# A two-layer attention trunk on eight cores: chunk 0 in two token halves, one chunk's modulation on TensorE, halo products late, modulation blocks moved, output weights in pairs

## The chip, the cores and the metric

The kernel runs on the 8 cores of one Trainium2 chip, each with TensorE (PE), VectorE (DVE), ScalarE (ACT), GpSimd (POOL), SyncE (SP, which here only issues DMAs) and 16 DMA engines. The cores don't talk to each other. The metric is the time on the device of the slowest core, in microseconds; the median over three executions is given. PE works at 1.2 or 2.4 GHz, as the chip grants; a granted clock of 1.00 in a row is 2.4 GHz, 0.50 is 1.2 GHz.

## The reference

One sequence of 1024 tokens of width 1024 goes through two layers, all in fp32. Every core gives one tile of 128 tokens of the output.

```python
# layer 0
shift, scale, gate = split(silu(c) @ a_ada_w + a_ada_b, 3)        # adaLN: one vector c
u = rms_norm(x, g) * (1 + scale) + shift
q, k, v, z = split(u @ a_w_in, 4)                                 # 8 heads, q and k in 2 sub-heads of 64
a = softmax(q1 k1') - lam * softmax(q2 k2')                       # causal, ALiBi, QK-normed
h = x + gate * ((rms_norm(a @ v) * silu(z)) @ a_w_out)
k_s, v_s = split((rms_norm(h) * (1 + kv_scale) + kv_shift) @ w_kv, 2)
# layer 1
u = rms_norm(h, g) * (1 + scale) + shift
q, z = split(u @ b_w_in, 2)                                       # 16 heads, window of 128, shared k_s, v_s
h = h + gate * ((window_attention_with_sinks(q, k_s, v_s) * silu(z)) @ b_w_out)
```

## The kernel before, in words

**Work of a core.** A core projects all 8 tiles of 128 tokens to keys and values, but only two tiles to queries: its own (t = 0) and its left neighbour, the halo (t = 1), whose layer-0 output layer 1's window needs. Its tokens are ordered so that these two come first.

**Precision by splitting.** Each fp32 operand of the large products is split into a high part, which ACT makes by a copy (`split_high`, L930; `u_hi`, L1069), and a low part, the difference, which DVE or POOL makes (`split_low`, L380; `low_rows`, L374). A product is then three matmuls: L553, L554 and L555.

**Units.** The weights come in chunks of 128x512 (256 KB), eight to a unit; chunk k is chunk k % 8 of unit k // 8. Units 0 to 7 are the input projections of the heads, units 8 and 9 hold the 16 chunks of layer 0's output product, and units 10 to 15 layer 1, loaded as pairs of chunks (`load_wb`). Chunks land in `raw` (4 slots), go to `w_hi` and `w_lo` (11 slots), and a load waits until the low half of the chunk four before it is made (`w_ready`, as `raw`'s slot is then free). POOL makes the low halves of even chunks, DVE mostly those of odd ones. SP issues all loads from one list, in order: a wait in it holds everything behind.

**Opening.** Eight x tiles are loaded, normed and turned on PE (L672); `X_GROUPS` says which tiles share a norm's chain (ACT squares L1024 and seeds, DVE variance and Newton steps, `x_diag` L1436). Even tiles are copied out by DVE (L1446), odd ones by ACT (L1036), and a turn waits for the copy of the tile two before it. Then chunk d of unit 0 needs two sums of the modulation: DVE multiplies a block of 128x1024 of `ada_w` with silu(c) and adds up (`modulation`, L1314; `first_block`), makes the scale (L1326), a weight half and the low rows. PE fills the wait with 26 products that nobody reads (`keep_clock`, L649), so that it is not idle, and then goes chunk by chunk through all eight token tiles (`project(0, i, (c,))`).

**Units 1 to 7.** While PE projects unit u, head h = u - 1 is scored (L604, L605), masked and maximised on DVE (L1384), exponentiated on ACT (L982), combined on DVE (`combine`, L1393 to L1401; it also waits for ACT's sums), turned (L612) and multiplied with the values (L621). The order on each engine is written out by hand. PE's order in a unit from 2 on ends with `project(u, 6)`, `turn_keys(2u)`, `project(u, 7)`; the next begins with `scores(h, 0, 0)` and `project(u, 0)`, which needs chunk after chunk of the new unit. DVE's ends with `keys_low(2u)` and `split_low(8u + 11)`. ACT's ends with the high halves of chunks 8u + 11 to 8u + 14; then come `copy_out(u, 7)`, squares, and chunk 8u + 15.

**Modulation blocks.** The 48 later blocks of `ada_w` (512 KB each) are computed on DVE, 7 in a unit from unit 1 on (`ADA_UNIT`, `later_modulation(u, i)`, the block's index is 7(u - 1) + i), through two buffers `adabuf`: load k waits until block k - 2 is computed (`ada_done`). In SP's list blocks (u + 1, 0) and (u + 1, 1) stand behind the load of chunk 8u + 12 and ahead of 8u + 13 to 8u + 15.

**The end of layer 0.** In unit 8 PE interleaves the last head with the output products (`out_a(t, half, heads)`); ACT makes the high halves of chunks 72 to 74 ahead of `keys_high(15)`, which `scores(7, 0, 1)` needs. Behind the last weighing come five products of the halo's second half, the gate as rows (L737), the turn of head 7's result (L629), and, when its split is there (`oT_lo`, L1421), head 7's products of both tiles. DVE gates the sums (L1609) and adds x (L1614), ACT squares them (L1179), the rows are turned (L792) and layer 1's products start (`project_b`, L801).

## Time and profile before

| | |
|---|---|
| median of 3 runs | 471.14 us (470.58 to 473.06) |
| the profiled execution, its own time | 472.5 us |
| its span on the slowest core (core 4) | 470.7 us |
| spans of the cores | 464.4 to 470.7 us |
| PE busy | 440.1 us, 93% |
| DVE, ACT, POOL busy | 342.7, 254.7, 90.1 us |

All views are of core 4. Times of rows count from the start of its span. A row of the timeline gives start, duration, engine, line, operation, tiles and count, and in brackets how long the engine had been idle and what released it. Matmuls are pipelined, so the distance of their starts is what they cost, not their duration. "issue" is a release that the profile can't name.

### The profile page before, as it was taken

Reading aid. Unit: us, or ns where it says so; the run is one execution under the profiler, and the core shown is the slowest. Engines: PE = TensorE matmul, PEld = TensorE weight load, DVE = VectorE, ACT = ScalarE, POOL = GpSimd, SP = SyncE. Lnnn points to the kernel's source line nnn. Section 1 sums busy time; section 2 is a strip of 40 time slices with the busy share of each in tenths; the row PEclk is TensorE's granted clock in tenths of the full one; section 3 lists DMA queues with packets and bytes.
Section 4 is the critical chain, followed back from the end, with each engine's and each line's share of the span. In section 5 each row is a group of like instructions: output and inputs, shape, how many; then the busy total and the mean of one; then the engine's idle time right before and its main releaser. Section 6 shows DMA issues by size and latency. Waiting matters only on the chain.

```text
span 470.7 us, 7699 instructions; the slowest of 8 cores (464.4 to 470.7 us)
## 1 busy us (share of the span) xinstructions
PE 440.1 (93%) x2768; PEld 376.4 (80%) x2768; DVE 342.7 (73%) x731; ACT 254.7 (54%) x596; POOL 90.1 (19%) x86
## 2 busy tenths in 40 slices
PE   5899899979999999899999999999997799999996
PEld 4787788879899799689979979988996587474762
DVE  2599978898897888779788789888955727233542
ACT  5776666645465475446646555564664535423740
POOL 0000044043023104202401320330240820000110
PEclk9999999998999999989999999999999999999999
DMA  8999961544535553542464354165126519991001
GB/s 227 320 325 325 302 177 45 167 171 133 145 104 156 163 173 103 150 151 91 158 186 151 131 153 157 61 224 170 47 69 212 185 44 301 316 362 45 0 1 45
DMA packets 28198, 75.86 MB, mean 161 GB/s; under 512 B 3072, under 2 KB 3328, under 8 KB 27904
## 3 DMA queue, kind: packets, MB, share of 16 engines
q1 hardware_dynamic: 28160, 75.37, 50.9%
q8 instruction: 22, 0.36, 0.3%
q14 instruction: 16, 0.13, 0.1%
HBM read 74.84 MB, written 0.52 MB: 160 GB/s over the span
## 4 chain that ended last, share of the span: by engine, by line
PE 62%; DVE 21%; ACT 7%; DMA 6%; issue 3%; SPq 0%; DVEq 0%; ACTq 0%
PE ps L553 10%; PE ps L555 10%; PE ps L554 10%; PE ps L801 9%; PE ps L621 5%; DVE w_lo L380 5%; DMA raw<-w_all 4%; PE ps L612 3%; DVE ada L1314 3%; PE ps L604 2%; PE ps L605 2%; DMA x_row<-x_rows 2%; PE ps L672 2%; DVE u_lo L374 2%; PE ps L873 2%
## 5 line engine op out<-in xcount | busy, mean ns | idle before, releaser
L553 PE MATMUL ps<-w_hi,u_hi 128*128 128x256 f32 (+1 forms) x512 | 163.8, 320 | 5.4 <-DVE u_lo L374 3.2
L555 PE MATMUL ps<-w_hi,u_lo 128*128 128x256 f32 (+1 forms) x512 | 159.4, 311 | 0.0
L554 PE MATMUL ps<-w_lo,u_hi 128*128 128x256 f32 (+1 forms) x512 | 159.4, 311 | 0.0
L553 PEld LDWEIGHTS ps<-w_hi,u_hi 128*128 128x128 f32 x512 | 98.1, 192 | 14.3 <-DVE w_lo L380 4.4
L554 PEld LDWEIGHTS ps<-w_lo,u_hi 128*128 128x128 f32 x512 | 98.3, 192 | 5.2
L555 PEld LDWEIGHTS ps<-w_hi,u_lo 128*128 128x128 f32 x512 | 98.1, 192 | 5.4
L1314 DVE CUSTOM_DVE_ANT_0 adabuf<-adabuf,c_silu,prm 128x1024 f32<-128x1024 f32 x52 | 81.8, 1577 | 0.0
L380 POOL TENSOR_TENSOR w_lo<-raw,w_hi 128x512 fp32r<-128x512 f32 x35 | 49.4, 1413 | 79.7 <-ACT w_hi L930 68.7
L930 ACT ACTIVATE w_hi<-raw 128x512 fp32r<-128x512 f32 x76 | 46.2, 625 | 21.5 <-DMA raw<-w_all 21.4
L982 ACT ACTIVATE e<-e,negm 128x1024 f32<-128x1024 f32 (+1 forms) x31 | 33.8, 1094 | 32.7 <-DVE negm L1384 32.7
L380 DVE TENSOR_TENSOR w_lo<-raw,w_hi 128x512 fp32r<-128x512 f32 x41 | 38.3, 937 | 4.7 <-ACT w_hi L930 4.5
L948 ACT ACTIVATE st<-ps 128x256 f32<-128x256 f32 x64 | 24.2, 387 | 30.6 <-PE ps L555 30.4
L621 PE MATMUL ps<-st,aT 128*128 128x128 f32 x240 | 29.9, 278 | 0.0
L621 PEld LDWEIGHTS ps<-st,aT 128*128 128x128 f32 x240 | 28.8, 195 | 0.3 <-ACT aT L989 0.2
L604 PE MATMUL ps<-kk,qst 128*128 128x512 f32 (+1 forms) x64 | 26.3, 410 | 2.8 <-issue 2.3
L1384 DVE CUSTOM_DVE_ANT_0 e<-ps,bias,negm 128x512 f32<-128x512 f32 x31 | 22.1, 748 | 5.9 <-PE ps L605 5.8
L605 PE MATMUL ps<-kk,qst 128*128 128x512 f32 (+1 forms) x64 | 24.8, 388 | 0.0
L1384 DVE CUSTOM_DVE_ANT_0 e<-ps,bias 128x512 f32<-128x512 f32 (+1 forms) x31 | 18.7, 624 | 5.0 <-PE ps L605 3.6
L1368 DVE TENSOR_TENSOR kk<-ps,kk 64x512 fp32r<-64x512 f32 x16 | 10.9, 684 | 15.3 <-ACT kk L975 15.2
L612 PE MATMUL ps<-ident,e 128*128 128x128 f32 x120 | 15.8, 273 | 6.0 <-DVE e L1401 6.0
L1401 DVE SCALAR_TENSOR_TENSOR e<-e,ratio 128x1024 f32<-128x1024 f32 (+1 forms) x15 | 19.2, 1281 | 0.5
L504 POOL TENSOR_SCALAR ez<-ez 128x256 f32<-128x256 f32 x8 | 3.2, 399 | 84.0 <-ACT st L948 84.0
(205 smaller groups left out, 703.6 us busy)
## 6 DMA issues: line engine op xcount, KB each, us to landing
adabuf<-ada_w SPq DMA_DIRECT2D x52, 512.0 KB, 3.9
raw<-w_all SPq DMA_DIRECT2D x76, 256.0 KB, 3.5
ada<-ada_w SPq DMA_DIRECT2D x12, 512.0 KB, 13.2
wb_ring<-w_b SPq DMA_DIRECT2D x12, 512.0 KB, 13.3
x_row<-x_rows SPq DMA_DIRECT2D x8, 512.0 KB, 9.7
raw<-w_b SPq DMA_DIRECT2D x4, 512.0 KB, 8.5
wb_u<-w_b SPq DMA_DIRECT2D x4, 512.0 KB, 9.8
wb_late<-w_b SPq DMA_DIRECT2D x4, 512.0 KB, 10.1
```

The lines of the kernel that those rows point to most:

```text
L380: eng.tensor_tensor(w_lo[:, w_slot(k), :], raw_chunk(k), w_hi[:, w_slot(k), :].bitcast(F32), ALU.subtract).then_inc(w_low[k % 2], 1)
L553: pe.matmul(o, s_hi, w_hi[:, s, t], start=start, stop=False)
L554: pe.matmul(o, s_hi, w_lo[:, s, t], start=False, stop=False)
L555: return pe.matmul(o, s_lo, w_hi[:, s, t], start=False, stop=stop)
L604: pe.matmul(o, qst[:, 0, 2 * t + s, :], kk[:, s, lo:hi], start=True, stop=False)
L605: mm = pe.matmul(o, qst[:, 1, 2 * t + s, :], kk[:, s, lo:hi], start=False, stop=True)
L621: mm = pe.matmul(ps[:, B_OUT, t * P:(t + 1) * P], aT[:, j * P:(j + 1) * P], st[:, V0 + NT * (h % 2) + j, :], start=(j == t), stop=(j == NT ...
L801: mm = pe.matmul(ps[:, bank, :], rows[:, c, :], wb_chunk(n), start=(c == 0), stop=(c == KD - 1))
L930: act.activation(w_hi[:, w_slot(k), :], raw_chunk(k), ACT.Copy).then_inc(w_high[k % 2], 1)
L982: act.activation(e, e, ACT.Exp, scale=-1.0, bias=negm[:, t, s:s + 1], accum_out=lsum[:, t, s:s + 1]).then_inc(exped, 1)
L1314: dve.tensor_tensor_reduce(weights, weights, c_silu[:, :], 1.0, prm[:, C_ADAB + j:C_ADAB + j + 1], ALU.mult, ALU.add, mod[:, j:j + 1]).the ...
L1384: dve.tensor_tensor_reduce(e, ps[:, B_SCORE + s, lo - FW * c:hi - FW * c], bias[:, t, lo:hi], -1.0, negm[:, t, 2 + s:3 + s] if c else HUGE ...
```

## The change

- Unit 0: chunk 0's rows are made in two halves of 512 tokens (`first_rows` on ACT, `first_low` on DVE), PE starts on the first four token tiles with the first; its two modulation blocks are computed among the turns of x. Chunk 1's two blocks are laid out anew by the host and multiplied on PE with one column of silu(c) each, 16 products into bank 5, in the place of the 26 filler products; DVE adds the bias (`second_blocks`). `u_low` counts one more, as chunk 0 gives two.
- Modulation blocks: unit 1 keeps two, units 2 to 6 have eight, unit 7 the rest (`ada_block`). Block (u, 7) stands at the end of DVE's unit, behind `split_low(8u + 11)`. In SP's list its load stands behind chunk 8u + 12, and block (u + 1, 1) between chunks 8u + 13 and 8u + 14.
- Chunks 72 to 79 are loaded as four pairs into `raw_out`, free memory of u_hi once the last projection is done; ahead of x rows, distances, two pairs of layer 1 and `w_kv`. POOL makes its four low halves ahead of the bias tables, ACT chunk 74's high half behind `keys_high(15)`.
- End of layer 0: the halo's products of heads 4 to 6 move behind head 7's products of the own tile, those of head 7 behind the first row turn; the gate's rows and the turn of head 7's result come before the rest of the halo's. On DVE and ACT the halo's gating, squares and roots come behind the first rows of layer 1. Filler falls from 14 and 4 products to 8.

```diff
 def load_ada(u, i):
-    k = ADA_UNIT * (u - 1) + i
+    k = ada_block(u, i)                      # i if u == 1 else 2 + 8 * (u - 2) + i
...
-            for u in range(1, A_HEADS + 1):
+            for u in range(1, A_HEADS):
                 k = 8 * (u + 1)
                 for c in range(4):
                     load_w(k + c)
                 if u == 1:
-                    load_ada(1, 2)
-                    load_ada(1, 3)
                     load_w(k + 4)
-                    load_ada(1, 4)
                     load_w(k + 5)
-                    load_ada(1, 5)
-                    load_ada(1, 6)
                     load_w(k + 6)
                     for i in range(2):
                         load_ada(2, i)
-                elif u < A_HEADS:
-                    for i in range(2, ADA_UNIT):
+                else:
+                    for i in range(2, ADA_UNIT - 1):
                         load_ada(u, i)
                     load_w(k + 4)
-                    for i in range(2):
-                        load_ada(u + 1, i)
...
+                    load_ada(u, ADA_UNIT - 1)
+                    if u + 1 < A_HEADS:
+                        load_ada(u + 1, 0)
+                    load_w(k + 5)
+                    if u + 1 < A_HEADS:
+                        load_ada(u + 1, 1)
+                for c in range(7 if u == 1 else 6, 8):
                     load_w(k + c)
+            sp.wait_ge(proj, A_HEADS * NT)
+            for m in range(KD // 2):
+                k = OUT_PAIRED + 2 * m
+                arrived(sp, OUT_PAIRED - RAW + m)
+                sp.dma_start(raw_out[:, 2 * m:2 * m + 2, :], w_all[k:k + 2].rearrange("c p n -> p c n")).then_inc(w_loaded[m], 16)
...
# VectorE, end of a unit
                 keys_low(2 * u)
                 split_low(dve, k + 11)
+                later_modulation(u, 7)
...
# TensorE, opening
+            for j in (2, 3):
+                pe.wait_ge(ada0_loaded[j], 16)
+                for c in range(KD):
+                    mm = pe.matmul(ps[:, 5, j - 2:j - 1], ada0_in[1][:, j - 2, c * P:(c + 1) * P], csil[:, c:c + 1],
+                                   start=(c == 0), stop=(c == KD - 1))
+            mm.then_inc(mod_turned, 1)
             open_bank(4)
-            keep_clock(5, 26)
...
# VectorE, opening
             x_roots(3)
-            x_variance(4)
-            x_out(4)
-            x_roots(4)
-            x_variance(5)
-            x_roots(5)
             dve.wait_ge(s_silu, 2)
             first_block(0)
+            x_variance(4)
+            x_roots(4)
+            x_out(4)
+            x_variance(5)
+            first_block(1)
+            x_roots(5)
+            first_scale(0)
             x_out(6)
...
+            first_low(0)
+            split_low(dve, 0)
+            first_block(4)
+            second_blocks()
+            first_scale(1)
+            first_low(1)
+            split_low(dve, 1)
+            first_block(5)
+            first_scale(2)
+            split_low(dve, 2)
+            low_rows(dve, 1)
...
# TensorE, end of layer 0
             weigh(h, 1)
-            out_a(1, 1, range(2, h))
-
             pe.wait_ge(gate_cols, 1)
-            gate_as_rows(range(0, 4))
+            gate_as_rows(range(KD)).then_inc(gate_rows, 1)
             turn_out(h)
-            gate_as_rows(range(4, KD)).then_inc(gate_rows, 1)
+            out_a(1, 1, range(2, 4))
             pe.wait_ge(o_split, A_HEADS)
-            for t in range(2):
-                for half in range(2):
-                    out_a(t, half, (h,)).then_inc(y_mm, 1)
+            for half in range(2):
+                out_a(0, half, (h,)).then_inc(y_mm, 1)
+            out_a(1, 1, range(4, h))
...
-            keep_clock(3, 14)
+            keep_clock(3, 8)
             turn_rows(0)
-            keep_clock(3, 4)
-            pe.wait_ge(y_gated, 4)
+            for half in range(2):
+                out_a(1, half, (h,)).then_inc(y_mm, 1)
+            pe.wait_ge(y_gated, 2)
```

## Rows read from the trace of the kernel before

**Rows 1.** The page's head and its groups of ACT's high halves.

```profile
span 470.7 us, 7699 instructions; the slowest of 8 cores (464.4 to 470.7 us)
PE 440.1 (93%) x2768; PEld 376.4 (80%) x2768; DVE 342.7 (73%) x731; ACT 254.7 (54%) x596; POOL 90.1 (19%) x86
...
L930 ACT ACTIVATE w_hi<-raw 128x512 fp32r<-128x512 f32 x76 | 46.2, 625 | 21.5 <-DMA raw<-w_all 21.4
```

**Rows 2.** Waits of PE: for what, total us, times, longest.

```profile
PE ps L553 <- DVE u_lo L374: 3.2, 7, 0.5
...
PE ps L604 <- issue: 2.3, 1, 2.3
PE ps L553 <- DVE w_lo L380: 2.0, 1, 2.0
```

**Rows 3.** Windows (two of three at half clock): stretch, length, busy time by engine, granted clock, DMA share, GB/s.

```profile
107.00:110.40 3.40, 3.40 (x18) 3.40 (x18) 2.06 (x5) 3.36 (x8) 0.40 (x1) 0.50 0.45 154
...
363.00:366.40 3.40, 3.27 (x8) 2.63 (x9) 2.39 (x6) 0.39 (x1) 2.03 (x3) 0.50 0.05 17
```

**Rows 4.** Chain of waits, opening: start, us, what.

```profile
21.75 1.22 DVE x_in L1446
...
27.68 1.02 ACT x_in L1036
...
33.16 1.14 DVE u_lo L374
34.30 1.20 DVE ada L1314
...
37.50 1.14 DVE u_lo L374
```

**Rows 5.** Landing of the first modulation block, issued at 6.0 us.

```profile
DMA to landing us min/median/max: 14.8/14.8/14.8
```

**Rows 6.** Chain of waits: the x turns and the 64-column fp32 products.

```profile
14.84 2.07 PE ps L672 x16
...
437.25 1.73 PE ps L873 x16
```

**Rows 7.** Timeline of unit 1: DVE's second combination, PE behind it.

```profile
102.98 1.32 DVE L1394 SCALAR_TENSOR_TENSOR l0e<-lsum 128x1 f32<-128x1 f32 x1
...
105.68 0.98 PE L612 MATMUL ps<-ident,e 128*128 128x128 f32 x7 [3.08 <-DVE e L1401]
```

**Rows 8.** Timeline of the border of units 6 and 7: DVE, POOL, PE.

```profile
311.18 1.63 DVE L380 TENSOR_TENSOR w_lo<-raw,w_hi 128x512 fp32r<-128x512 f32 x1
...
313.37 1.30 POOL L380 TENSOR_TENSOR w_lo<-raw,w_hi 128x512 fp32r<-128x512 f32 x1 [1.12 <-ACT w_hi L930]
...
316.33 0.39 PE L553 MATMUL ps<-w_hi,u_hi 128*128 128x512 f32 x1
```

**Rows 9.** SP's loads 62 to 64; landings of weight loads at 309.75, 147.53, 98.57.

```profile
309.75 3.88 SPq L393 DMA_DIRECT2D raw<-w_all  x3
...
DMA to landing us min/median/max: 2.9/2.9/2.9
...
DMA to landing us min/median/max: 4.6/4.6/4.6
...
DMA to landing us min/median/max: 5.0/5.0/5.0
```

**Rows 10.** Timeline of unit 8: ACT waits for chunk 73; PE's scores.

```profile
358.62 0.63 ACT L930 ACTIVATE w_hi<-raw 128x512 fp32r<-128x512 f32 x1 [2.52 <-DMA raw<-w_all]
...
363.13 0.76 PE L604 MATMUL ps<-kk,qst 128*128 128x512 f32 x1 [2.31 <-issue]
```

**Rows 11.** Timeline of the end of layer 0: head 7's result on DVE and PE.

```profile
384.83 0.61 DVE L1416 SCALAR_TENSOR_TENSOR ob<-ps,o_rs,zs 128x128 f32<-128x128 f32 x2
...
386.88 0.38 PE L629 MATMUL ps<-ident,ob 128*128 128x128 f32 x2
...
388.34 0.50 PE L553 MATMUL ps<-w_hi,oT_hi 128*128 128x512 f32 x1 [0.65 <-DVE oT_lo L1421]
```

110 lines of the change are left out of this document (68 added, 42 removed).

## The prediction, made before the changed kernel was run

> **What bounds the kernel now.** I read the page's head first: TensorE (PE) is busy 93% of a span of 470.7 us [rows 1]. So an edit pays only where PE idles, and the second view is the waits of PE. Its largest entries are 6.0 us for combined scores from VectorE (DVE; two waits, one in unit 1, one in unit 8), 3.2 us in seven pieces of 0.5 for token rows in unit 0, 2.3 us ahead of scores in unit 8, and 2.0 us for one low half of a weight chunk [rows 2]. Third come the timelines at those places, and then at a place where PE does not wait: the border between two heads, where it only just gets its weights. I read the granted clock last, by windows: it stood at half, 1.2 of 2.4 GHz, in 3.4 us from 107.0, again from 199.1, and from 363.0 (the first and the last of three in [rows 3]), each of them just behind an idle stretch of PE, of 3.1, 2.0 and 2.3 us.
>
> **Opening (unit 0).** The seven 0.5 us pieces say that DVE sets the pace: per chunk it does two modulation dots of 1.20, a scale, a low half of weights and the low rows of 1.14, and the low rows of chunks 0 and 1 start 4.34 us apart [rows 4]. PE needs some 3.8 of each 4.34. The change takes chunk 1's two dots (2.4 us) off DVE, brings chunk 0's forward among the x turns, and replaces the clock filler on PE (26 products) by 16 one-column products.
> What I get by walking the queues: dot 0 now stands ahead of the variance of x tile 6, and its block lands at 6.0 + 14.8 = 20.8 [rows 5], just when DVE arrives there; so it pushes the seeds and roots of tile 6 by 1.2 us, the copy of tile 4 behind them ends at 24.7 instead of 23.0 [rows 4], and the turn of tile 6 needs that copy's bank. The turn of tile 7 then ends at about 29.0 instead of 27.7. Only behind it come the one-column products. Their price isn't in the trace. The nearest row is the 64-column fp32 products of layer 1: 16 instructions in 1.73 us, 0.108 each [rows 6]. The x turns show two instructions for one fp32 product (16 for 8, 2.07 us, 0.129 each [rows 6]), so 16 products are 32 instructions: 3.5 us, bounds 1.7 (16 instructions) and 4.1 (32 at 0.129). At 3.5 the sums are ready at 32.6, and DVE, which has reached them at 30.9, waits 1.7. From there it needs scale, half of chunk 0's low rows, a weight half, one dot, a scale, a weight half (3.7 us) and the low rows of chunk 1 (1.14): ready at 37.6 against 38.64. Gain 1.0; at the bounds 2.7 and 0.5. Chunk 0 in halves gains nothing by itself, as PE is at its products until 32.6; the seven later chunks keep 4.34 us each, so the 1.0 arrives whole at the end of unit 0.
> The Trainium skill (TensorE: Matmul & The Clock Gate, LDWEIGHTS) states that a load of the stationary operand takes its columns over 1.2, in ns. By it a one-column product costs the load of 128 columns, 107 ns, and the estimate would be 3.4 us; no row here has one column.
>
> **Unit 1.** It has lost five of seven dots. Three of them stood ahead of places where PE waits: 0.76 us ahead of the key turn at 83.35 and 0.36 at 88.12 go, and two dots go in front of the second combination. The 3.08 us of idle ahead of 105.68 stays nearly whole, though: that combination also waits for ScalarE's exponentials, which follow PE's scores, and for GpSimd, which halves the bias in the same 2.87 us (a 128x1 operation beside it took 1.32 us, and PE waited 3.08 [rows 7]). I get the combination at 104.3 instead of 105.6: gain 1.4, between 1.0 and 3.1 (all the idle).
>
> **Borders of units 2 to 7: the step that decides.** The five dots taken from unit 1 go to units 2 to 6, one each, as block (u,7), the last thing DVE does in a unit, behind the low half of chunk 8u+11. DVE's 1.2 us more per unit is covered by its idle time (it is busy 73% [rows 1]). What is not covered is SP. Blocks use two buffers, so the load of block (u+1,1) waits until (u,7) has been computed (before: until (u,6), far earlier), and in SP's order this load now stands ahead of weight loads 8u+14 and 8u+15. SP issues in order, so both weights wait for a dot that they have nothing to do with.
> In numbers, at the border of units 6 and 7. The low half of chunk 59 ends at T = 312.81 (311.18 + 1.63); load 63 waited for just that, and load 62 was issued at 309.75 and landed 2.9 later [rows 8, 9]. Its low half, on GpSimd, ran 313.37 to 314.67, and PE used it at 316.33 [rows 8]; chunk 63 came just in time, 0.7 later. After: the dot ends at T + 1.2 = 314.05, the block's load goes out, 62 at about 314.45 (4.7 late), 63 at 314.85 (2.0 late). The landing is bounded by 2.9 (alone) and 5.0 (0.37 us behind a block load, at 98.57); I take 4.6, of a load behind two block loads inside a unit [rows 9]. Then 62 lands at 319.05, ScalarE's copy takes 0.63 [rows 1], GpSimd 1.30: ready 320.98, and PE waits 4.65 us for it. Chunk 63 lands later still; ScalarE has copy-outs and squares ahead of it that were blocked behind 62, so it comes about as late. Bounds 3.0 and 5.1 us; I take 4.7. PE gets nothing of it back, as PE has no other wait of note inside units 2 to 7 [rows 2]. There are five such borders (u = 2 to 6): 23.5 us, less the 2.0 that PE already waited at one [rows 2], 21.5.
> The clock on top: of the four idle stretches of 2.0 us or more three were followed by 3.4 us at half clock. The price of one is half of 3.4, 1.7 us, as PE was busy through most of it [rows 3]. Five stretches by 3/4 by 1.7 is 6.4, less the 1.7 already paid at 199: 4.7 (bounds 0 and 6.8).
> The Trainium skill (DMA: Bandwidth & Descriptors, Queues, rings and completion order) states that each DMA engine takes one issuer's descriptors in ring order. By it the two weights can't overtake the block's 512 KB; at the page's 358 GB/s per core (its Bandwidth section) that is an estimated 1.5 us more than a lone load and a stall of 4.5 instead of 4.7. The 5.0 of [rows 9] points the same way.
>
> **Unit 8 and the halo.** Chunks 72 to 79 now come as four pairs into free memory, waiting for the last projection (PE, about 350.5) instead of for a slot each. Before, ScalarE sat 2.52 us for chunk 73 and more for 74, with the key copy queued behind; PE's scores at 363.13 had idled 2.31 [rows 10]. After, the first pair is issued at 352.3 and lands near 356, the key copy stands behind 73 alone and starts when PE has turned the keys (357.9): gain 2.3, at worst 1.0 if the pair lands 1.3 later. SP: x rows, the distances, two layer-1 pairs and the KV weights move behind the pairs; distances land near 364 as before, since the same 3 MB are ahead. GpSimd's four low halves now precede its 16 bias tables, and finish earlier; the tables end long before layer 1's maxima. The combinations of this unit still run beside them, so I leave the second 2.9 us wait.
> Then the output of head 7: the turn of its result stood at 386.9 behind five products of the other half; now DVE's result (385.4) decides. From turn to split it took 1.46, so the split is there at 386.9 and PE, with two products in between, ready at 387.05 instead of 388.34 [rows 11]: gain 1.3. The halo's products of head 7 now stand between the first row turn and the first layer-1 product: six matmuls of 0.23, 1.4 us of PE, where filler of four products and a wait for DVE filled 1.3: -0.1. Net 1.2. Tile 1's rows have 7 us of project_b as cover. The risk is two PE gaps of some 1.6 us (filler cut from 14 to 8).
>
> **Sum**, against the profiled execution (472.5 us, span 470.7): + 21.5 + 4.7 - 1.0 - 1.4 - 2.3 - 1.2 = + 20.3, so 492.8; the median of the runs is 1.4 below the profiled one: 491.4, say 491. With every bound at its kind end: 13.0 + 0 - 2.7 - 3.1 - 2.3 - 1.3 = + 3.6, 474.7 on the scale of the median; at its bad end: 23.5 + 6.8 - 0.5 - 1.0 - 1.0 - 0 = + 27.8, 499.
>
> **Rivals.** (1) Faster: the borders cost nothing and the rest stands, 471.1 - 5.9 = 465. Place: SP at the load of block (u+1,1). It decides for faster if load 62 goes out by 316.33 - 1.30 - 0.63 - 2.9 = 311.5, 2.6 us before I have it. For: DVE idles in every unit and PE's need lies 3.5 behind T. Against: T itself follows PE's key turn, so nothing moves the dot forward. (2) The border costs only what chunk 63's own 2 us delay makes it (chunk 62 hidden because GpSimd and PE lie otherwise than read): 5 x 2.0 - 2.0 with no loss of clock, - 5.9: 473. For: only 1.7 us of slack of chunk 62 are uncertain. Against: the same 4.7 us of delay. (3) The one-column products let the clock fall at the opening: 3.4 us at half, 1.7 more, minus what PE's 0.5 of slack per chunk returns; under 1.7 on top of my forecast. For: filler is removed. Against: PE has no gap there.
>
> **Numbers.** Forecast 0.82 (own range 480 to 500), rival 1 0.08, rival 2 0.08, something beyond 500 0.02. Range 479 to 500, which leaves out rival 1 and most of rival 2. With 0.5% (2.4 us) as what can be told from no change: faster 0.08 (rival 1), same 0.06 (most of rival 2), slower 0.86.
>
> **What would show it.** Right: five waits of PE of 3 to 5 us for w_lo inside the first token tile of units 3 to 7, load 8u+14 issued 0.4 behind a block load; half clock behind most; units of 43 to 46 us; DVE waits near 31 for PE; no wait ahead of scores (h,0,1) in unit 8. Wrong: load 8u+14 issued before the dot ends, or PE waits under 2 us at these borders.

## The result, and the profile after

The changed kernel takes 495.11 us (median of 4 runs, 494.33 to 527.79) against 471.04 us for the kernel before (4 runs on the same chip, 470.58 to 473.06). The ratio is 1.0497, with a 95% interval of 1.0456 to 1.0537: slower by 5%, or 23 to 24 us. The forecast was 491.0 in a range of 479 to 500. In some executions the cores of one die, or of both, run at a lower clock: such runs are left out of all ratios here, though not of the medians (x8 has no other, and so no ratio), and such cores of the profiles too (what is left is called undisturbed).

The page of the changed kernel, for its slowest core, core 3 (first row: span; then busy time of PE; the granted clock in 40 slices; the costliest group of products: form, count, busy, mean ns, idle before it and what ended it):

```profile
span 493.5 us, 7618 instructions; the slowest of 8 cores (484.0 to 493.5 us)
...
PE 446.5 (90%) x2728; PEld 379.5 (77%) x2728; DVE 337.1 (68%) x729; ACT 254.5 (52%) x598; POOL 86.5 (18%) x86
...
PEclk9989999989999799799989999998999889999999
...
L575 PE MATMUL ps<-w_hi,u_hi 128*128 128x256 f32 (+1 forms) x512 | 168.0, 328 | 22.7 <-POOL w_lo L398 19.5
```

Against [rows 1] the span is 22.8 us longer, and PE, 93% busy before, is 90% busy. The clock row (a slice is 12.3 us) is below nine in slices 14, 17, 21 and 28, where four of the five borders lie, and at the opening, in unit 1 and in unit 8 besides. The waits of PE name the place (for what; total us, times, longest):

```profile
PE ps L575 <- POOL w_lo L398: 19.5, 5, 4.3
...
PE ps L634 <- DVE e L1446: 4.4, 2, 2.3
...
PE ps L614 <- DVE st L1402: 2.0, 1, 2.0
```

Of [rows 2] the 6.0 us for combined scores are 4.4 and the 2.3 us ahead of scores are gone; the 2.0 us for a low half has become five waits of 3.5 to 4.3. Over the eight cores the 40 waits of this kind take 3.0 to 5.8 us, their median is 3.2. The timeline of the last of the five, the border of units 6 and 7 ([rows 8, 9] of before), DVE, SP, ACT, POOL and PE in turn:

```profile
329.52 1.64 DVE L398 TENSOR_TENSOR w_lo<-raw,w_hi 128x512 fp32r<-128x512 f32 x1
331.08 1.27 DVE L1355 CUSTOM_DVE_ANT_0 adabuf<-adabuf,c_silu,prm 128x1024 f32<-128x1024 f32 x1
...
332.39 0.33 SPq L438 DMA_DIRECT2D adabuf<-ada_w  x1
332.76 6.74 SPq L411 DMA_DIRECT2D raw<-w_all  x5
...
337.17 0.63 ACT L958 ACTIVATE w_hi<-raw 128x512 fp32r<-128x512 f32 x1 [7.41 <-DMA raw<-w_all]
...
337.88 1.26 POOL L398 TENSOR_TENSOR w_lo<-raw,w_hi 128x512 fp32r<-128x512 f32 x1 [7.27 <-ACT w_hi L958]
...
339.19 0.63 PE L575 MATMUL ps<-w_hi,u_hi 128*128 128x512 f32 x1 [3.85 <-POOL w_lo L398]
339.62 0.63 PE L576 MATMUL ps<-w_lo,u_hi 128*128 128x512 f32 x1
340.05 0.63 PE L577 MATMUL ps<-w_hi,u_lo 128*128 128x512 f32 x1
```

Read it from the bottom: PE waited 3.85 us for POOL, POOL for ACT, ACT 7.41 us for a weight chunk, and that chunk left SP at 332.76, 0.37 behind the load of block (7,1), which left the moment the dot of (6,7) ended (331.08 + 1.27). PE's products behind the wait take 0.63 us each where [rows 8] had 0.39, and start 0.43 apart, so the clock has fallen. Windows behind the first and the last of the five waits say so too (stretch, length, busy time by engine, granted clock, DMA share, GB/s):

```profile
159.40:162.80 3.40, 3.40 (x10) 2.55 (x11) 3.26 (x8) 1.05 (x6) 0.00 (x0) 0.50 0.44 137
339.20:342.60 3.40, 3.40 (x10) 2.38 (x11) 3.26 (x8) 1.08 (x6) 0.00 (x0) 0.53 0.52 151
```

On each of the eight cores every one of the five borders is followed by a stretch at 0.50, of 3.4 us or, in 11 of the 40 cases, all of them at the first two borders, of 6.8 us.

The table splits the time by marks of PE: the start of the first scores, the first weighing product of head n (wn; for head 7 the first of its second half), the first product of layer 1, the end. It is worked out from the timelines of PE on all undisturbed cores (median over them of each stage), in us:

```
kernel                     first   to head 0  unit 1  units 2-6  unit 8    end of    layer 1   span,
                           scores  weighed    (w0-w1) (w1-w6)    (w6-w7)   layer 0             median core
before                     84.3    15.0       36.2    195.6      45.7      16.1      73.3      467.0
the changed kernel         82.5    15.0       35.0    223.3      44.0      15.2      72.9      488.5
x1 loads first             82.7    15.0       35.2    197.7      43.9      15.2      72.9      463.1
x2 blocks alone            84.2    15.0       34.9    225.3      45.9      16.1      73.3      494.7
x3 filler, 28              82.6    15.0       35.1    227.2      44.4      15.2      72.9      493.0
x4 dot early               82.8    15.0       35.1    204.0      44.2      15.2      73.1      470.8
x5 filler, 15              82.4    15.0       35.0    216.7      44.2      15.2      72.9      482.6
x6 = x1, old opening       83.8    15.0       34.9    197.4      43.9      15.2      72.9      462.9
x7 = x1, unit 8 order      82.2    15.0       34.9    196.7      42.8      15.2      73.2      460.3
x8 = x1, filler, opening   83.5    15.0       35.2    196.9      44.0      15.2      72.9      463.7
x10 = x1, old halo         82.9    15.0       35.0    196.9      44.0      16.1      73.0      463.9
x11 = x1, old blocks       83.0    15.0       36.2    194.6      44.1      15.2      73.4      461.8
x9 combined                83.2    15.0       35.9    195.0      42.8      15.2      72.9      461.8
x12 = x9, wide columns     82.3    15.0       35.9    194.7      42.8      15.2      72.9      459.7
```

The whole loss is in one column: 27.7 us between the weighing of head 1 and of head 6 (five borders). No other stage of the change is longer. How exact such a median is can be read from x1, x6, x7, x8 and x10, which have the same program in units 2 to 6: 196.7 to 197.7.

### The profile page after: what moved, and what is told of

Same layout as the page of the kernel before. It is cut to its first block, busy times and chain, and to the rows that moved or that the text cites. A ratio compares the mean times of both kernels' runs of the same rounds, so it can differ in the third digit from the quotient of the medians.

```text
span 493.5 us, 7618 instructions; the slowest of 8 cores (484.0 to 493.5 us)
## 1 busy us (share of the span) xinstructions
PE 446.5 (90%) x2728; PEld 379.5 (77%) x2728; DVE 337.1 (68%) x729; ACT 254.5 (52%) x598; POOL 86.5 (18%) x86
## 4 chain that ended last, share of the span: by engine, by line
PE 61%; DVE 18%; ACT 8%; DMA 7%; issue 4%; POOL 1%; SPq 0%; DVEq 0%; ACTq 0%
PE ps L575 11%; PE ps L577 10%; PE ps L576 10%; PE ps L827 8%; DMA raw<-w_all 5%; PE ps L643 5%; DVE w_lo L398 4%; PE ps L634 3%; DVE adabuf L1355 2%; PE ps L626 2%; PE ps L627 2%; DVE ada L1355 2%; PE ps L901 1%; PE ps L832 1%; DMA x_row<-x_rows 1%
## 5 line engine op out<-in xcount | busy, mean ns | idle before, releaser
L575 PE MATMUL ps<-w_hi,u_hi 128*128 128x256 f32 (+1 forms) x512 | 168.0, 328 | 22.7 <-POOL w_lo L398 19.5
L577 PE MATMUL ps<-w_hi,u_lo 128*128 128x256 f32 (+1 forms) x512 | 161.7, 316 | 0.0
L576 PE MATMUL ps<-w_lo,u_hi 128*128 128x256 f32 (+1 forms) x512 | 161.5, 315 | 0.0
L575 PEld LDWEIGHTS ps<-w_hi,u_hi 128*128 128x128 f32 x512 | 99.4, 194 | 35.9 <-POOL w_lo L398 21.9
L576 PEld LDWEIGHTS ps<-w_lo,u_hi 128*128 128x128 f32 x512 | 99.6, 194 | 5.2 <-issue 0.5
L958 ACT ACTIVATE w_hi<-raw 128x512 fp32r<-128x512 f32 x68 | 40.5, 621 | 41.6 <-DMA raw<-w_all 41.4
L398 POOL TENSOR_TENSOR w_lo<-raw,w_hi 128x512 fp32r<-128x512 f32 x31 | 43.5, 1404 | 97.7 <-ACT w_hi L958 97.7
L398 DVE TENSOR_TENSOR w_lo<-raw,w_hi 128x512 fp32r<-128x512 f32 x37 | 33.4, 907 | 2.5 <-ACT w_hi L958 2.3
L1385 DVE TENSOR_REDUCE n_ssum<-sq 128x12 f32<-128x768 f32 (+1 forms) x16 | 13.0, 815 | 25.8 <-ACT sq L983 25.8
L626 PE MATMUL ps<-kk,qst 128*128 128x512 f32 (+1 forms) x64 | 25.4, 397 | 0.4 <-DVE negm L1429 0.4
L627 PE MATMUL ps<-kk,qst 128*128 128x512 f32 (+1 forms) x64 | 24.3, 379 | 0.0
## 6 DMA issues: line engine op xcount, KB each, us to landing
raw<-w_b SPq DMA_DIRECT2D x4, 512.0 KB, 12.3
```

The lines of the kernel that those rows point to most:

```text
L398: eng.tensor_tensor(w_lo[:, w_slot(k), :], raw_chunk(k), w_hi[:, w_slot(k), :].bitcast(F32), ALU.subtract).then_inc(w_low[k % 2], 1)
L575: pe.matmul(o, s_hi, w_hi[:, s, t], start=start, stop=False)
L576: pe.matmul(o, s_hi, w_lo[:, s, t], start=False, stop=False)
L577: return pe.matmul(o, s_lo, w_hi[:, s, t], start=False, stop=stop)
L626: pe.matmul(o, qst[:, 0, 2 * t + s, :], kk[:, s, lo:hi], start=True, stop=False)
L627: mm = pe.matmul(o, qst[:, 1, 2 * t + s, :], kk[:, s, lo:hi], start=False, stop=True)
```

## The experiments

### SP's order undone: x1_loads_first

```diff
                     load_w(k + 5)
-                    if u + 1 < A_HEADS:
-                        load_ada(u + 1, 1)
                 for c in range(7 if u == 1 else 6, 8):
                     load_w(k + c)
+                if 1 < u < A_HEADS - 1:
+                    load_ada(u + 1, 1)
```

> The changed kernel with one edit: from unit 2 on, SP issues the load of modulation block (u+1, 1) behind the weight chunks 8u+14 and 8u+15 and not ahead of them. The dot of block (u, 7), which that load waits for, stays where it is, and so does everything else. Theory (the border stall is SP's order): PE's wait for w_lo, 19.5 us in five borders, goes, and with it the five to seven stretches at half clock behind the borders (the changed kernel's units 2 to 6 are 28.3 us longer than before's on the median core); time 465 to 469 us, so faster than the kernel before by 2 to 6 us, as the opening (1.8 by the markers), unit 1 (1.2) and unit 8 (about 2.3) keep their gains. Rival A (the dot itself costs: 1.3 us more of DVE between keys_low and the next unit's work): a stall of 0.6 to 1.3 us stays at each border, 469 to 474. Rival B (the weight chunks are then late for another reason, for instance because they share the rings with the dot loads behind them): over 480.

Measured: 468.39 us, ratio to the kernel before 0.9899 (0.9873 to 0.9925). One load moves behind two others and, by the ratios, 28 us are gone (25.4 by the spans of the table); the kernel is now 1% faster than before. The same border on core 3, SP and DVE:

```profile
304.36 3.43 SPq L411 DMA_DIRECT2D raw<-w_all  x2
308.67 0.33 SPq L438 DMA_DIRECT2D adabuf<-ada_w  x1
...
307.36 1.27 DVE L1355 CUSTOM_DVE_ANT_0 adabuf<-adabuf,c_silu,prm 128x1024 f32<-128x1024 f32 x1
```

Two weights, chunks 62 and 63, leave before the dot ends; the block's load leaves right behind it, as before, and nobody waits for it. In the waits of PE on that core no w_lo is left above the seventh place (the first entries that are not of the opening):

```profile
PE ps L634 <- DVE e L1446: 3.9, 2, 2.1
...
PE ps L614 <- DVE st L1402: 1.5, 6, 0.3
```

Theory held, rival B fell. Rival A holds in small: units 2 to 6 take 197.7 us in place of 195.6, so the dot on DVE costs 0.4 us per border, and 0.2 to 0.6 by the other runs with or without it (x11 below has 194.6). It shows as waits of PE: 0.2 for the low half of chunk 61 at each border, and 0.2 to 0.3 for the normed keys at some.

### The blocks alone: x2_blocks_alone

The kernel before, with ADA_UNIT = 8, `ada_block`, the eighth dot and SP's order of the change, and nothing else of it.

> The kernel before with only the modulation blocks moved: unit 1 has two dots, units 2 to 7 eight each, the eighth behind split_low(k + 11), and SP's order of loads as in the changed kernel (the load of block (u+1, 1) ahead of weight chunks 8u+14 and 8u+15). Opening, pairs of output weights and end of layer 0 as before. Theory: this part alone carries the whole loss: five PE waits of 3.5 to 4.3 us and half clock behind each, +24 to +29 us, less 1.2 us in unit 1 and about 1 in unit 8, so 493 to 499 us, at or above the changed kernel's 495. Rival: the stall needs the other parts too (chunk 0 and 1's new opening sets the phase of the engines): under 480.

Measured: 499.85 us, ratio 1.0584 (1.0533 to 1.0635). On core 5 the waits of PE lead with

```profile
PE ps L558 <- POOL w_lo L386: 17.4, 6, 4.5
```

The part brings the whole loss without the others; they make the changed kernel 0.9% (4 us) faster than this one. Its other columns of the table are those of before, but for unit 1 (34.9); the 1 us that I expected in unit 8 did not come (45.9 against 45.7). Rival fell.

### The wait against the clock: x3_filler and x5_filler_fit

```diff
                 for c in chunks:
                     k = 8 * u + c
+                    if i == 0 and c == 6 and u > 2:
+                        pe.wait_ge(a_copied, 2 * (u - 1))
+                        keep_clock(4, 28)        # x5_filler_fit: 15
                     if i == 0:
                         w_ready(pe, k)
```

> The changed kernel with 28 products of the 128x128 identity (some 3.3 us at full clock by the 0.117 us of each in the kernel before) on PE right ahead of its wait for w_lo of chunk 6 of units 3 to 7; the late weights are as late as they were. It separates the wait from the clock that falls behind it. Theory: the waits of 3.5 to 4.3 us stay (as filler plus a rest), but the clock stays up behind the borders: 5 times 1.7 us or more back, 484 to 489 us, border units 2 to 6 then 40.5 to 42.5 us each on the median core and not 44.5. Rival A: the clock falls all the same, since something else than the idle time pulls it down: 494 to 498. Rival B: half the 28 us is not from waits at all; then under 480 cannot come either, but borders show below 43 without the clock falling.

Measured: 497.41 us, ratio 1.0516 (1.0469 to 1.0564); outside the forecast, no better than the change. The reason is my price of a filler product. On core 3 (timeline of PE, then a window behind it):

```profile
244.75 6.41 PE L674 MATMUL ps<-ident 128*128 128x128 f32 x56
```

```profile
250.90:254.30 3.40, 3.40 (x21) 2.88 (x20) 0.78 (x2) 1.70 (x6) 0.00 (x0) 1.00 0.66 184
```

28 products are 56 instructions, and I had priced an instruction, not a product: 6.2 us of filler where the wait was 3.5. The clock stayed at 1.00 behind all borders on all cores, but each border paid for the length of the filler: 227.2 - 197.7 = 29.5, 5.9 each. So the run shows that filler keeps the clock up; what the clock is worth it does not show. x5 has 15 products:

> The changed kernel, SP's order of loads included, with 15 products of the identity ahead of the wait for w_lo of chunk 6 in units 3 to 7. In x3_filler one product took 0.23 us and not 0.117, so that 28 of them ran 6.4 us, longer than the wait; 15 take 3.4 us, as long as the wait of 3.1 to 4.3. Theory (each border's loss is the wait, 3.5, and 1.7 of half clock behind it): the clock stays up, the wait stays, a border unit takes 39.3 + 3.6 = 42.9 us on the median core and not 44.5, and the time is 5 x 1.6 = 8 us under the changed kernel's: ratio to the kernel before 1.031 to 1.037. Rival A (the clock falls all the same): 1.048 to 1.054. Rival B (the loss is the filler's length alone, and the clock costs nothing): the unit would be at 44.4 with the clock up.

Measured: 490.4 us, ratio 1.0396 (1.036 to 1.0432). One border on core 2, and the window behind it:

```profile
240.74 3.51 PE L674 MATMUL ps<-ident 128*128 128x128 f32 x30
244.03 0.49 PE L575 MATMUL ps<-w_hi,u_hi 128*128 128x512 f32 x1
...
245.26 0.50 PE L575 MATMUL ps<-w_hi,u_hi 128*128 128x512 f32 x1 [0.28 <-DVE w_lo L398]
...
246.48 0.65 PE L617 MATMUL ps<-ident,st 128*128 128x128 f32 x4 [0.26 <-DVE st L1405]
```

```profile
245.00:248.40 3.40, 2.88 (x15) 2.20 (x16) 2.52 (x7) 2.18 (x8) 0.00 (x0) 1.00 0.48 157
```

Now the filler is as long as the wait (3.3 us), the clock stays up, and the borders take 216.7 us: a border unit 43.3, where I had 42.9, and so 1.04 and not 1.031 to 1.037. With x1 this splits the 27.7 us: 2.1 for the dot on DVE (197.7 - 195.6), 19.0 for the late weights (216.7 - 197.7), 6.6 for the clock (223.3 - 216.7), 1.3 us a border. By the other four runs with the program of x1 in these units up to 1.0 us less falls to the dot and more to the weights. Rival A and rival B fell.

The rows also say why 3.4 us at half clock cost less than 1.7. In the changed kernel the products behind the wait start 0.43 us apart (339.19, 339.62, 340.05), at full clock 0.23. Some eight of them fill 3.4 us, so by these two numbers an estimated 1.6 us would be lost. But right behind the long wait PE at full clock sits idle twice more, 0.28 for the low half of chunk 63 and 0.26 for the normed keys (x5, above). At half clock its own products fill that time. On core 3 it is 3.73 us from 339.19 to the first product of the next token tile (342.92), in x5 3.08 (244.03 to 247.11): 0.65 is lost at this border. Where the clock falls later, less comes back: cores 0, 2, 4 and 6 of the changed kernel, whose waits are as long as the filler, have 5 to 7 stretches of 3.4 us each and take 5 to 7 us longer over the five borders than x5 does (221.4 to 223.1 against 216.0 to 216.9), about 1.0 a stretch.

### The dot moved, SP's order kept: x4_dot_early

```diff
                 out_norm(h)
+                later_modulation(u, 7)
                 keys_low(2 * u)
                 split_low(dve, k + 11)
-                later_modulation(u, 7)
```

> The changed kernel with the dot of block (u, 7) moved on DVE from behind split_low(k + 11) to between out_norm(h) and keys_low(2u), SP's order of loads as in the changed kernel. It tells SP's order from the dot's place: the dot ends some 2 to 3 us sooner, so that the load of block (u+1, 1) and the two weight chunks behind it go out sooner, but keys_low and split_low are 1.35 us later. Theory (what counts is when the dot lets SP go on): each border stall shrinks by what the dot gains, from 3.5 to 4.3 us to some 1.5 to 2.5, and the clock stays up behind some of the borders: 477 to 487 us. Rival (the dot is not what SP waits for, or the two moved operations take its place): no change, 493 to 498.

Measured: ratio 1.0049 (1.0021 to 1.0077), below the forecast, which came to 1.013 to 1.034: 90% of the loss is gone ((1.0497 - 1.0049) / 0.0497) with the order of the loads left as it is. The dot now starts at 228.48 and SP goes on at once (core 3, SP):

```profile
230.34 0.33 SPq L438 DMA_DIRECT2D adabuf<-ada_w  x1
230.71 7.52 SPq L411 DMA_DIRECT2D raw<-w_all  x6
```

The low half of chunk 8u+11 ends at 232.46 here (231.77 + 0.69), so chunk 8u+14 leaves 1.75 ahead of it; in the changed kernel it left 1.6 behind it (332.76 against 331.16). 3.3 us sooner, not 2 to 3: on this core that is all of the wait (on others up to 1.8 us of it stay at some borders). What is left is a new one, as keys_low now stands behind the dot:

```profile
PE ps L626 <- issue: 4.9, 5, 1.0
```

Five waits of 1.0 ahead of scores, most of the 6.3 us by which units 2 to 6 are longer than in x1 (204.0 - 197.7). It is the moment of the dot's end that counts, through SP.

### The opening: x6_old_opening and x8_clock_kept

x6 is x1 with the hunks of the opening undone (PE's one-column products, first_rows, second_blocks, the 26 filler products back).

> x1_loads_first with the opening of the kernel before: chunk 0 in one piece, no one-column products, chunk 1's dots on VectorE behind the turns of x, the 26 filler products back. Undoes one part of the change where SP's order no longer hides it. Theory (the new opening brings 1.8 us by the markers of the first scores, in spite of the half clock of 3.4 or 6.8 us that all eight cores show behind the one-column products): first scores at 84.3 on the median core and not 82.7, ratio to the kernel before 0.9935 and so 0.0035 above x1_loads_first's 0.9899. As the prediction has it (1.0 us): 0.992. Rival (the half clock takes the gain back on the slowest core, on which two of them stand): no difference to x1_loads_first, 0.990.

Measured: 469.38 us, ratio 0.9952 (0.9922 to 0.9981), against 0.9899 (0.9873 to 0.9925) for x1. By the ratios the opening brings 2.5 us, with intervals that touch; by the marks the first scores come 1.1 us later (83.8 against 82.7), and the spans of the median cores are equal. So it brings something between 0 and 2.5, and the 1.0 of the prediction lies in it. The run doesn't decide between the expectation's 1.8 and the prediction's 1.0. Over all runs, the first scores come at 82.65 in the median of 64 undisturbed cores with the new opening, and at 84.15 in that of 24 with the old one (before, x2, x6): 1.5 sooner.

x8 is x1 with eight filler products among and behind the one-column products:

```diff
                 for c in range(KD):
+                    if c % 4 == 2:
+                        keep_clock(4, 1)
                     mm = pe.matmul(ps[:, 5, j - 2:j - 1], ...
...
+            keep_clock(4, 4)
             open_bank(4)
```

> x1_loads_first with eight filler products of the identity at the opening: one ahead of every fourth one-column product, and four behind the last. By 0.23 us each (x3_filler) they hold the second blocks up by 0.9 us and PE's first product of chunk 0 by up to 1.8. Theory (one-column products do not hold the clock, although PE is busy with them back to back for 3.6 us, and all eight cores pay 1.7 to 3.4 us for that right behind them): most cores stay at full clock, the first scores come 0 to 2 us sooner, ratio 0.986 to 0.990. Rival A (the fall comes from the turns of x before, or from the wait behind): still half clock on six cores or more, and the added 0.9 to 1.8 us stand: 0.991 to 0.994. Rival B (clock kept, but the delay eats it): 0.989 to 0.991 with no half clock at the opening.

Measured: no ratio. Of the six undisturbed cores of its profile five show half clock at the opening all the same. A window on core 0:

```profile
32.00:35.30 3.30, 3.30 (x12) 2.40 (x11) 2.88 (x7) 2.76 (x4) 0.00 (x0) 0.50 0.98 361
```

and the first scores come at 83.5, not 82.7. I took it for rival A. That was too quick: x12 below shows the products themselves to be the cause. What this run shows is that eight fillers among and behind them did not keep the clock up. Nor is the later start of the scores a price of the clock. The one-column products with the fillers between them take 4.5 us here (27.49 to 32.01 on core 0) where x1 has 3.6, and from their end to the first scores it is 50.2 or 50.3 us on each of the six cores, as in every other run with such products (see x12).

### Unit 8: x7_unit8_order

```diff
-            split_high(k + 7)
             roots(2 * h + 1)
-            for j in range(8, 10):
-                split_high(k + j)
+            split_high(k + 7)
             keys_high(2 * h + 1)
+            for j in range(8, 10):
+                split_high(k + j)
...
-            split_low(dve, k + 7)
             group_norm(2 * h + 1)
+            split_low(dve, k + 7)
```

> x1_loads_first with another order on ScalarE and VectorE at the start of unit 8: the split of chunk 71 behind the roots of the keys' norm (and its low part behind group_norm), and the splits of the first pair of output weights behind keys_high. SP's order as it is, with chunk 71 landing 2.6 to 4.7 us after its issue ahead of four pairs. Theory (on the cores with a late chunk 71, four of eight in x1_loads_first, turn_keys waits 1.3 to 2.3 us because the roots stand behind the split of a chunk that nobody needs yet): the wait goes, the slowest cores end about 2 us sooner, ratio to the kernel before 0.985 to 0.987 after 0.9899. Rival (the splits that are now later hold PE up at the output products, or the next wait for VectorE's e takes over): 0.989 to 0.992.

In the changed kernel the place looks so on core 3 (ACT; PE; SP's first three pairs):

```profile
380.29 0.63 ACT L958 ACTIVATE w_hi<-raw 128x512 fp32r<-128x512 f32 x1 [2.96 <-DMA raw<-w_all]
...
382.09 1.15 ACT L958 ACTIVATE w_hi<-raw_out 128x512 fp32r<-128x512 f32 x2 [0.83 <-DMA raw_out<-w_all]
...
382.90 0.66 PE L614 MATMUL ps<-ident,st 128*128 128x128 f32 x4 [2.05 <-DVE st L1402]
...
376.21 1.41 SPq L492 DMA_DIRECT2D raw_out<-w_all  x3
```

ACT sits 2.96 us for chunk 71, issued at 375.77, and PE's key turn waits 2.05 for what stands behind it on ACT. I put the late landing (4.5 us) down to the pairs issued from 0.4 us behind it. The other cores don't bear that out. All eight issue three pairs 0.44, 0.87 and 1.38 us behind chunk 71, and on four of them (0, 2, 4, 6) it lands in 2.6 to 2.7 us, on the other four in 4.0 to 4.5. Windows behind its issue on core 3 and on core 2 (last two numbers: DMA share, GB/s):

```profile
376.00:379.00 3.00, 3.00 (x16) 2.60 (x15) 2.94 (x7) 1.27 (x3) 1.29 (x1) 1.00 0.24 12
```

```profile
372.80:375.80 3.00, 3.00 (x16) 2.58 (x15) 2.51 (x8) 1.51 (x4) 1.12 (x1) 1.00 0.80 230
```

On core 3 hardly any data moves in these 3 us, neither the chunk's nor the pairs' (12 GB/s against 230). So it is not that the pairs take the engines from the chunk. What delays it no run took apart.

In x1 four of eight cores have PE's wait; on core 2:

```profile
PE ps L614 <- DVE st L1402: 4.7, 7, 2.3
```

and in x7 none of the four undisturbed cores has it (core 6; its 1.2 lies in unit 1):

```profile
PE ps L614 <- DVE st L1402: 2.5, 6, 1.2
```

Measured: 467.7 us, ratio 0.9901 (0.9862 to 0.994), which can't tell the theory's 0.985 to 0.987 from the rival's. The stage does: unit 8 takes 42.8 us (median of the four cores) and 43.9 in x1, and their longest span is 462.6 against 464.9. x9 and x12 have the same order and the same 42.8, and of their 14 cores one has a wait there over 0.9 us (1.03). The mechanism is shown, its worth in the run time was not resolved here.

### The end of layer 0: x10_old_halo

x1 with the halo hunks undone (both y tiles behind turn_out, 14 + 4 fillers, both rows together).

> x1_loads_first with the end of layer 0 of the kernel before: both y tiles behind turn_out, gated(1) ahead of row_variance(0), both rows' squares together, the 14 + 4 fillers. Values the halo part, which the prediction put at 1.2 us. Theory: 1.1 us between the second weigh of unit 7 and the turn of its output come back, and 0.2 us behind it go, 0.9 to 1.3 us in all on every core, ratio 0.992. Rival (the gain lies in the pairs and ScalarE's order, not in the halo products): no difference at these marks, ratio 0.990.

Measured: 469.29 us, ratio 0.9946 (0.9925 to 0.9968) against 0.9899 (0.9873 to 0.9925). The marks give 16.1 for 15.2 at the end of layer 0 and 0.1 behind it: 0.9 to 1.0 us, on each core, as the theory has it; the ratios give 2.2 with intervals that touch. The rival fell.

### Everything but the blocks: x11_old_blocks

x1 with seven blocks in every unit again and SP's loads for them in the old order.

> The changed kernel without the move of the modulation blocks (seven in every unit again, five more dots in unit 1, none behind split_low(k + 11), SP's loads in the old order); opening, pairs and end of layer 0 as in the change. With x2_blocks_alone it takes the change apart: what the blocks cost against what the rest brings. Theory (the blocks carry the whole loss, the other parts gain the opening's 1.1 to 1.8, unit 8's 1.4 to 2.3 and the end's 1.3): no wait for w_lo over 1 us at any border, units 2 to 6 at 38.9 us, unit 1 at 36.2, ratio 0.987 to 0.991. As the prediction's steps have it (1.0 + 2.3 + 1.2 = 4.5 us): 0.9905. Rival (some of the gain of x1_loads_first comes from unit 1's missing dots, and the rest is worth less than 2 us): over 0.993.

Measured: ratio 0.991 (0.9881 to 0.9938), where the prediction's steps gave 0.9905. Units 2 to 6 take 194.6 (1.0 less than before), unit 1 is back at 36.2. The three parts that are not the blocks bring 4.2 us (0.9% of 471), where the prediction had 4.5. The move of the blocks, with SP's order mended, is worth nothing that can be told: against x11 x1 gains 1.0 in unit 1 and loses 3.1 in units 2 to 6 by the marks, its median span is 1.3 longer, and its ratio is 0.001 lower. With x2 the change is taken apart: the blocks 27.5 us, the rest -4.2, together 23.3 of the 23 to 24 measured.

### A version faster than both: x9_combined and x12_wide_columns

x9 is x11 with the order of x7 and, in unit 1,

```diff
-                    turn_weights(h, 1)
-                    turn_keys(2 * u)
                     project(u, 7, range(4))
+                    turn_weights(h, 1)
+                    turn_keys(2 * u)
+                    project(u, 7, range(4, 6))
                     weigh(h, 1)
-                    project(u, 7, range(4, KD))
+                    project(u, 7, range(6, KD))
```

> The version that the runs so far point to: the changed kernel with the modulation blocks as before (seven in each of the units 1 to 7, SP's loads too), unit 8's order of x7_unit8_order, and in unit 1 four chunks of project(1, 7) moved ahead of turn_weights(0, 1), into PE's wait of 2.1 us there. Expected against x1_loads_first's 0.9899: units 2 to 6 at 38.9 us and not 39.3 (-2.0 us), unit 1 back by the five dots (+1.0), unit 8 (-1 on the median core, -2 on the slowest), the filled wait (-1.0 and on some cores -1.7 of half clock): ratio 0.978 to 0.986, 462 to 465 us on a chip where the kernel before takes 471. Rival (the moved products hold turn_weights and the copy of aT behind it up by as much, and the unit 1 dots eat the rest): 0.987 to 0.991.

Measured: ratio 0.9844 (0.9823 to 0.9865); the undisturbed runs took 464.19 to 465.43 us. That is in the forecast's 0.978 to 0.986, at its upper end. The wait for combined scores is down from 3.9 in x1 and 4.9 in x11 (core 0, PE):

```profile
PE ps L635 <- DVE e L1448: 2.6, 2, 1.8
```

but unit 1 as a whole gained only 0.3 on x11 (35.9 for 36.2): on some cores a wait of 1.1 to 1.2 for a low half of GpSimd's follows 12 us later. Half of the rival's story is true there.

x12 is x9 with

```diff
-                    mm = pe.matmul(ps[:, 5, j - 2:j - 1], ada0_in[1][...], csil[:, c:c + 1],
+                    mm = pe.matmul(ps[:, 5, (j - 2) * 64:(j - 1) * 64], ada0_in[1][...], csil[:, c:c + 1].to_broadcast([P, 64]),
...
-   ps[:, 5, 0:2]
+   ps[:, 5, 0:65:64]
```

> x9_combined with the 32 one-column products of the opening made 64 columns wide (the same column of silu(c) 64 times), and VectorE reading one column of each 64. The work that counts is the same; PE puts 64 columns through for each weight load. Theory (the half clock at 31 to 38 us comes from what PE does in the one-column products: busy back to back, but with next to nothing streamed): by x3_filler's 0.23 us for 128 columns a product of 64 takes 0.113 to 0.13 us, at most 0.5 us more in all; the clock stays up on most cores, the first scores come 1.2 to 1.7 us sooner than x9_combined's 82.6 to 83.7 on its undisturbed cores, ratio 0.980 to 0.983. Rival A (the fall comes from the thin work before, the turns of x with their waits, as x8_clock_kept's fillers suggest): half clock on five or more of eight cores as before, ratio 0.983 to 0.987. Rival B (wide products take 0.2 us and more each, 3 us in all): second blocks late, first scores 1 to 3 us later, ratio over 0.987.

The products and what follows on PE, x1 on core 2 (one column):

```profile
28.44 3.63 PE L701 MATMUL ps<-csil,ada 128*128 128x1 f32 x32
31.93 1.10 PE L682 MATMUL ps<-c_bc,junk 128*128 128x512 f32 x2
32.47 0.83 PE L575 MATMUL ps<-w_hi,u_hi 128*128 128x512 f32 x1
33.10 0.63 PE L576 MATMUL ps<-w_lo,u_hi 128*128 128x512 f32 x1
```

x12 on core 2 (64 columns):

```profile
28.06 3.68 PE L702 MATMUL ps<-csil,ada 128*128 128x64 f32 x32
31.58 1.08 PE L683 MATMUL ps<-c_bc,junk 128*128 128x512 f32 x2
32.10 0.80 PE L576 MATMUL ps<-w_hi,u_hi 128*128 128x512 f32 x1
32.73 0.39 PE L577 MATMUL ps<-w_lo,u_hi 128*128 128x512 f32 x1
```

Both are 32 instructions of 0.113 and 0.115 us each, back to back, with the same instructions behind them. Behind the one, 0.63 us a product, behind the other 0.39. The windows of x1, during and behind the products:

```profile
28.70:32.10 3.40, 3.40 (x32) 3.40 (x32) 1.98 (x4) 2.92 (x4) 0.00 (x0) 1.00 0.99 310
33.20:36.40 3.20, 3.20 (x12) 2.71 (x11) 2.85 (x6) 3.17 (x4) 0.00 (x0) 0.50 0.97 325
```

and of x12:

```profile
32.00:35.40 3.40, 3.40 (x21) 2.83 (x20) 3.01 (x8) 3.13 (x4) 0.00 (x0) 1.00 1.00 352
```

In x12 none of the eight cores is at half clock behind these products (core 0 is once, ahead of them); in x1 all eight are, for 3.4 or 6.8 us. The theory of the cause held; rivals A and B fell. Its price did not. The first scores come at 82.3, 0.9 us sooner than in x9, but that is no gain of the clock: the products themselves end 0.85 sooner in the median (32.05 against 32.9), by what lies ahead of them. From the end of the products to the first scores it is 50.2 or 50.3 us on all eight cores of x12, and also on all 64 undisturbed cores of the nine runs with one-column products and no filler, of which 54 are at half clock behind them and 10 are not. In the changed kernel, for instance, core 0 (6.8 us at half clock) goes from 32.3 to 82.6, core 2 (none) from 31.0 to 81.2. The time at half clock costs nothing here: at full clock PE only waits for VectorE's low rows instead (0.83 us at 36.97 on core 1). Measured: 464.71 us, ratio 0.9821 (0.9736 to 0.9906), an interval that holds x9's 0.9844. That x12 does better than x9 is shown for the clock alone, not for the time. Both beat both kernels: x9 is 1.6% faster than the kernel before and 6.2% faster than the changed one (0.9844 / 1.0497 = 0.938).

## Why the prediction was right, and where it was off

The sum was + 20.3 us on the profiled scale and the span grew by 22.8; in the median 491 against 495.1. The mechanism was the one named, at the one place named. That the borders came out so near (26.2 against 27.7) is partly luck: the wait was put 2.5 too high, the dot, put at nothing, was 2.1 and the clock 1.9 too low.

- **SP's order at the border.** The dot ends 1.2 us behind the low half of chunk 59, as reckoned (332.35 against 331.16); the block's load is out at once, chunk 62's 0.37 behind it (0.4 reckoned), landing 4.4 later (4.6 reckoned, in bounds of 2.9 and 5.0; over the 40 borders 3.5 to 6.3, median 3.7), then 0.63 and 1.26. x1 shows by one edit that SP's order carries the loss, x2 that the move of the blocks brings it alone. By the Trainium skill (DMA: Bandwidth & Descriptors, Queues, rings and completion order) the weights come behind the block, and the trace agrees: the block lands 4.1 us after 332.39, the two weights behind it. The stall of 4.5 worked out from its figure was an estimate, and like the row's 4.7 above the 3.85 of the trace.
- **The mis-sized term: the stall, 4.7 us, measured 3.5 to 4.3 on core 3, 19.5 in sum, and 3.4 at most on core 2, 16.1 in sum (median of all 40: 3.2).** On core 3 the weight's readiness was right to 0.2 us: 8.2 behind the low half of chunk 59 by the working (320.98 - 312.81), 8.0 in the trace (337.88 + 1.26 - 331.16). PE's need was not. I held it at 3.5 behind the low half of chunk 59 (316.33 - 312.81); PE came to chunk 62 at 335.34, 4.2 behind it, as at all 40 borders. Where the landing takes 3.7 and not 4.4, the wait is shorter by that. The dot I had called covered by DVE's idle time holds up the low half of chunk 61 (PE waits 0.2 for it) and the work around it: x1 shows 0.4 us a border with nothing else changed. So I counted as a wait for chunk 62 what PE loses earlier in the unit: 21.5 reckoned for the waits (net of before's 2.0), 19.0 plus 2.1 measured.
- **The second mis-sized term: the clock, 4.7 us net, measured 6.6.** I let 3 of 4 waits be followed by 3.4 us at half clock. All five were, on all eight cores, and in 11 of 40 cases for 6.8 us: 21.7 us of half clock per core ((11 x 6.8 + 29 x 3.4) / 8). Half of that is 10.8; by x5 the clock costs 6.6 in all, 1.3 a border, so my 1.7 for each stretch was too much and the number of stretches too low. The 1.7 took PE as busy through the stretch and nothing as coming back; but at the slower clock PE's products fill two small waits right behind the long one (0.28 and 0.26 us in x5), and a stretch of 3.4 us costs about 1.0.
- **Sum of the borders**: 26.2 reckoned, 27.7 measured (2.1 + 19.0 + 6.6).
- **Opening**: gain 1.0; the marks give 1.8 for the change and 1.1 between x6 and x1. The steps: products of one column end at 32.3 (32.6), 3.63 us for 32 instructions (3.5), DVE waits 1.49 (1.7), low rows of chunk 1 are ready at 37.5 (37.6). By the Trainium skill (TensorE: Matmul & The Clock Gate, LDWEIGHTS) an instruction would be 107 ns; the trace has 113.

```profile
28.64 3.63 PE L701 MATMUL ps<-csil,ada 128*128 128x1 f32 x32
...
32.38 0.16 DVE L1366 TENSOR_TENSOR mod<-ps,prm 128x2 f32<-128x2 f32 x1 [1.49 <-PE ps L701]
...
36.26 1.22 DVE L392 TENSOR_TENSOR u_lo<-u_tmp,u_hi 128x1024 fp32r<-128x1024 f32 x1
```

- **Rival 3, which had no chance of its own in the forecast, is true in its mechanism and not in its price**: behind the one-column products the clock falls, on six of eight cores in the changed kernel. I argued against it that PE has no gap there. It has none, and the clock falls. But it costs nothing: with or without the fall, 50.2 to 50.3 us pass from the end of the products to the first scores (x12). I had named up to 1.7, less what PE's slack of 0.5 per chunk returns; the slack returns all of it.
- **Unit 1**: gain 1.4, measured 1.2.
- **Unit 8**: gain 2.3, measured 1.7 on the median core. The wait ahead of scores [rows 10] went as reckoned. The step that failed is ACT's order: I had looked only at how soon the pairs land. Chunk 71, which nobody needs yet, stands on ACT ahead of the roots that the key turn needs; on core 3 it lands 4.5 behind its issue, ACT waits 2.96 for it, and PE 2.05. x7 takes that wait away, 1.1 us more.
- **End of layer 0**: 1.2, measured 0.9 to 1.3 (16.1 to 15.2, and 0.4 behind it in the table); x10 gives 1.0 back when it is undone.

Open: why the time of x1 and x6 differs by 2.5 us where marks and spans differ by 1.1 or not at all; why chunk 71 lands late on some cores; and why the half clock lasts 3.4 us at one border and 6.8 at another. The length of the wait does not tell them apart: at the second border core 2 waits 3.15 us and has 6.8, core 1 waits 4.29 and has 3.4.

## What to carry to other kernels

When an operation is moved to the end of a unit, ask which load waits for it and what stands behind that load in the issuing queue: here a 1.3 us dot held two weight loads that had nothing to do with it, and moving one issue behind those two was worth 28 us by the ratios. Load what the bottleneck engine needs next ahead of any load that waits for a computation. Don't put the split of an operand that nobody needs yet in front of needed work on the engine behind: its load may land late on some cores. And before a fallen clock is given a price, look whether PE sets the pace there: at the borders 3.4 us of it cost about 1.0, at the opening, where DVE does, nothing.

## What the runs showed of the hardware

- A TensorE that is busy back to back can still lose its clock: behind 32 instructions of one column (3.63 us, PE busy 3.40 of 3.40) it was at 0.50, 1.2 GHz, on all eight cores of x1, and on 54 of 64 undisturbed cores of all runs with them; behind 32 of 64 columns, which took 3.68 us, it was at 1.00 on all eight of x12. Widening them to 64 columns cost 0.05 us for the 32.
- A product of two 128x128 fp32 operands is two instructions and 0.23 us; the groups' counts and means are of instructions, and to price a product by them is off by two (x3_filler).
- Filler held the clock over a wait of 3 to 4 us (1.00 behind all borders of x3 and x5 on undisturbed cores), at its own length where it outlasts the wait. Eight fillers among and behind the one-column products did not (0.50 on five of six cores of x8).
- A 256 KB weight load issued 0.37 us behind a 512 KB block landed 3.5 to 6.3 us after its issue (40 borders of the changed kernel, median 3.7), always behind the block. Three 512 KB pairs issued from 0.44 us behind such a load do not by themselves hold it up: on four cores of the changed kernel it still landed in 2.6 to 2.7 us, on the other four in 4.0 to 4.5.
- Products of 512 columns start 0.43 us apart at 0.50 and 0.23 at 1.00 (changed kernel and x5).
